# First stage of a fused block rebuilt: scale as a row, shift as a column, groups of 256 tokens

**Profile.** How to read it: one execution, slowest core, us unless ns; L and a number is a source line. 1 busy time by engine, 2 the same in 40 slices (tenths; PEclk the granted TensorE clock), 3 DMA queues, 4 the chain that set the end, 5 groups by cost and what they waited for, 6 DMA issues and landing times.

```text
span 1325.9 us, 20710 instructions
## 1 busy us (share of the span) xinstructions
PE 1254.6 (95%) x7753; PEld 1101.3 (83%) x7753; DVE 676.9 (51%) x1871; ACT 453.5 (34%) x1209; POOL 147.5 (11%) x181
## 2 busy tenths in 40 slices
PE   5488999999999999999999999999998969999996
PEld 2487999999999999999999987777775637888874
DVE  0678212110035555430013457887889547888873
ACT  1673000011101111111111138877888522434341
POOL 0122000000012112100000023413340000000000
PEclk8699999999999999999999999999999979999998
DMA  9422412121214545621214486544625384555521
GB/s 350 140 96 94 177 52 91 52 80 63 79 64 152 184 146 176 238 99 66 78 49 149 152 252 175 161 123 99 202 66 164 118 247 143 170 180 180 187 93 49
DMA packets 117068, 180.12 MB, mean 136 GB/s; under 512 B 12179, under 2 KB 86580, under 8 KB 113117
## 3 DMA queue, kind: packets, MB, share of 16 engines
q1 hardware_dynamic: 105430, 138.63, 32.7%
q0 software_dynamic: 11552, 40.36, 9.3%
HBM read 119.57 MB, written 59.51 MB: 135 GB/s over the span
## 4 chain that ended last, share of the span: by engine, by line
PE 85%; DVE 9%; DMA 3%; issue 1%; ACT 1%; SPq 1%; POOL 0%; DVEq 0%; ACTq 0%
PE psum L1024 22%; PE psum L1025 22%; PE psum L1026 22%; PE psum L1167 5%; PE psum L1192 5%; PE psum L1178 5%; DVE h_lo L1559 2%; DMA ada_w<-w_ada 2%; PE psum L1201 1%; DVE h_f L1555 1%; PE psum L1234 1%; PE psum L1087 1%; DVE logits L1843 1%; PE psum L1265 1%; PE psum L979 1%
## 5 line engine op out<-in xcount | busy, mean ns | idle before, releaser
L1024 PE MATMUL psum<-h_hi,w_hi 128*128 128x416 f32 (+1 forms) x1200 | 425.5, 355 | 15.6 <-DVE h_f L1607 10.3
L1025 PE MATMUL psum<-h_lo,w_hi 128*128 128x416 f32 (+1 forms) x1200 | 420.5, 350 | 0.0
L1026 PE MATMUL psum<-h_hi,w_lo 128*128 128x416 f32 (+1 forms) x1200 | 418.8, 349 | 0.0
L1024 PEld LDWEIGHTS psum<-h_hi,w_hi 128*128 128x128 f32 x1200 | 226.3, 189 | 23.4 <-issue 17.2
L1025 PEld LDWEIGHTS psum<-h_lo,w_hi 128*128 128x128 f32 x1200 | 226.4, 189 | 1.3
L1026 PEld LDWEIGHTS psum<-h_hi,w_lo 128*128 128x128 f32 x1200 | 226.2, 188 | 1.3
L1447 ACT ACTIVATE probs<-logits,stats 128x256 f32<-128x256 f32 (+1 forms) x352 | 160.7, 458 | 51.9 <-DVE stats L1843 51.4
L1772 DVE COPY main<-psum 128x416 f32<-128x416 f32 (+1 forms) x70 | 39.5, 581 | 160.0 <-PE psum L1026 160.0
L1024 PE MATMUL psum<-wo_hi,y_hi 128*128 128x512 f32 x288 | 116.8, 406 | 3.7 <-DVE y_lo L1940 3.7
L1026 PE MATMUL psum<-wo_hi,y_lo 128*128 128x512 f32 x288 | 114.3, 397 | 0.0
L1025 PE MATMUL psum<-wo_lo,y_hi 128*128 128x512 f32 x288 | 114.1, 396 | 0.0
(11 more groups left out here) (257 smaller groups left out, 1524.0 us busy)
## 6 DMA issues: line engine op xcount, KB each, us to landing
w_raw<-w_tiles POOLq DMA_DIRECT2D x30, 512.0 KB, 5.1
mix_dram<-o_st POOLq DMA_DIRECT2D x36, 264.0 KB, 3.7
mix_in<-mix_dram SPq DMA_DIRECT2D x16, 594.0 KB, 4.0
gate_dram<-main SPq DMA_DIRECT2D x9, 1024.0 KB, 3.9
qk_dram<-main SPq DMA_DIRECT2D x9, 1024.0 KB, 5.6
ada_w<-w_ada SPq DMA_DIRECT2D x4, 2048.0 KB, 17.2
x_in<-x_prompt SPq DMA_DIRECT2D x16, 512.0 KB, 4.5
plain_dram<-main SPq DMA_DIRECT2D x8, 1024.0 KB, 4.0
```

The source lines that it names most:

```text
L1024: pe.matmul(out, hi, mhi, start=start, stop=False)
L1025: pe.matmul(out, hi, mlo, start=False, stop=False)
L1026: return pe.matmul(out, lo, mhi, start=False, stop=stop)
```

**Old kernel.**

- time, median of 3 runs: 1327.99 us (1325.37 to 1328.5)
- the profiled execution's own time: 1327.56 us
- its span: 1325.9 us
- TensorE busy (PE): 1254.6 us, 95%
- VectorE busy (DVE): 676.9 us, 51%
- ScalarE busy (ACT): 453.5 us, 34%
- GpSimd busy (POOL): 147.5 us, 11%

**Reference program.**

```python
mod = jnp.einsum("nd,de->ne", jax.nn.silu(c), w_ada) + b_ada      # w_ada 1024 x 3072
shift, scale, gate = jnp.split(mod[:, None, :], 3, axis=-1)
h = _rmsnorm(x, norm_g) * (1.0 + scale) + shift                   # x 2048 x 1024
z = jnp.einsum("nld,de->nle", h, w_in)                            # w_in 1024 x 3840
```

**Modification.**

- Of `w_ada`, the scale columns are loaded first and alone; `(1 + scale) * g` becomes a row, spread over all partitions by TensorE (`s_bc`), and one VectorE instruction multiplies a block of `x` by its reciprocal norm and this row, before the block is turned.
- The turned block stands in PSUM until ScalarE has copied its high part and VectorE has subtracted for its low part, each in one instruction of 1024 elements per partition. GpSimd no longer subtracts, and there is no copy of `h` in SBUF.
- The shift is not added to `h`. It is one more column beside the samples' eight, its weights loaded between the blocks of `x`; the projection of this column is a bias per feature, which is added when a tile leaves PSUM (`zb`). Tiles 0 and 1 get it in one pass over the finished tile.
- The first two tiles go in eight groups of 256 columns, the last with the sample and shift columns; PSUM banks 4 to 7 form two places for turned blocks. `x` has five buffers instead of six.
- Tiles 2 to 29 begin with the fifth group, so that the bias comes first. In tile 29 VectorE computes the samples' decode logits ahead of copying that tile's sample columns.

The core of the diff (`...` marks what is left out, above all lines taken out, which stand in the kernel before):

```diff
-TT = T + NS
+TT = T + NS + 2
 GROUP = 416
 GROUPS = [(g * GROUP, min(TT, (g + 1) * GROUP)) for g in range(5)]
+ORDER = (4, 0, 1, 2, 3)
...
+        zs9 = keep.put("zs9", [P, NT, NS + 1])
+        zs_t = zs9[:, :, 0:NS]
+        zb = keep.put("zb", [P, 2])
...
+        FIRST = 256
+        FIRST_GROUPS = [(FIRST * g, FIRST * (g + 1) if g < 7 else TT) for g in range(8)]
+        SCALE, ROWS, SAMPLES = "shift products", "shift rows", "samples"
+        TURNED = ({(0, 4): 2, (1, 1): 3}, {0: 4, 3: 5}, {0: 6, 3: 7}, {0: 8, 2: SCALE, 4: 9}, {0: 10, 2: ROWS, 4: 11},
+                  {0: 12, 2: SAMPLES, 4: 13}, {0: 14, 3: 15}, {})
+        PLACES = [0, 1] + [w for g in TURNED for w in g.values()]
+        def place(what):
+            return 4 + 2 * (PLACES.index(what) % 2)
...
+        def turned(n):
+            return psum[:, place(n):place(n) + 2, :].rearrange("p b (k t) -> p (b k) t", t=P)
...
+            sp.dma_start(c_sb[:], c_t).then_inc(c_xs_loaded, 16)
+            sp.dma_start(scale_w[0], wv[:, :, D:D + 512]).then_inc(ada_loaded[0], 16)
+            sp.dma_start(consts[:], const).then_inc(const_loaded, 16)
+            sp.dma_start(g_t[:], norm_g).then_inc(rows_loaded, 16)
+            sp.dma_start(b_mod[:], b_ada[:, D:2 * D]).then_inc(rows_loaded, 16)
+            sp.dma_start(scale_w[1], wv[:, :, D + 512:2 * D]).then_inc(ada_loaded[1], 16)
             def x_load(n):
...
+                if n >= 5:
+                    sp.wait_ge(xt_ready, n - 4)
+                sp.dma_start(x_in[n % 5][:], x_prompt[P * n:P * n + P, :]).then_inc(x_loaded[n % 5], 16)
+            for n in range(2):
                 x_load(n)
-            for dst, src in ((g_t[:], norm_g), (pool_scale_t[:], pool_scale), (conv_w_t[:], conv_w),
-                             (neg_sink[:], sink)):
+            for n in range(2, 5):
+                x_load(n)
+            sp.wait_ge(mod_mm, 2)
+            sp.dma_start(b_late, b_ada[:, 0:2 * D].rearrange("n (a c) -> n a c", c=512)).then_inc(late_loaded, 16)
+            sp.wait_ge(setup_ready, 2)
+            sp.dma_start(xs_in[0:NS, :], x_sample).then_inc(c_xs_loaded, 16)
...
+            for n in range(5, 16):
                 x_load(n)
+                if n in (6, 8):
+                    j = (n - 6) // 2
+                    sp.dma_start(shift_w[j], wv[:, :, 512 * j:512 * j + 512]).then_inc(ada_loaded[2 + j], 16)
...
-                sp.wait_ge(bank_free[4], t + 1)
+                if ts < 2:
+                    sp.wait_ge(bias_added, ts + 1)
+                else:
+                    sp.wait_ge(bank_free[ORDER[-1]], t + 1)
...
+            def place_free(what):
+                i = PLACES.index(what) - 2
+                if i < 0:
+                    pe.wait_ge(s_ready, 1)
+                    return
+                last = PLACES[i]
+                if last == SCALE:
+                    pe.wait_ge(mod_copied, 4)
+                elif last == ROWS:
+                    pe.wait_ge(xs_ready, 1)
+                elif last == SAMPLES:
+                    pe.wait_ge(hs_ready, 1)
+                else:
+                    pe.wait_ge(h_ready, last + 1)
             def x_tile(n):
                 pe.wait_ge(xn_ready, n + 1)
-                if n >= 2:
-                    pe.wait_ge(xt_copied[n % 2], n // 2)
+                place_free(n)
                 for k in range(KD):
-                    m = pe.transpose(psum[:, 4 + 2 * (n % 2) + k // 4, (k % 4) * P:(k % 4 + 1) * P],
-                                     x_in[n % 6][:, k * P:(k + 1) * P], ident)
+                    m = pe.transpose(psum[:, place(n) + k // 4, (k % 4) * P:(k % 4 + 1) * P],
+                                     x_in[n % 5][:, k * P:(k + 1) * P], ident)
                 m.then_inc(xt_ready, 1)
             def strips(n, w):
...
                                       start=(r == 0), stop=(r == 1))
                 return m
...
+            def scale_row(j):
                 pe.wait_ge(mod_copied, j + 1)
...
+                pe.matmul(bank(2 + j), consts[:, C_SELP:C_SELP + P], scale_part[:, 512 * j:512 * j + 512],
+                          start=False, stop=True).then_inc(s_mm, 1)
+            def shift_products():
+                place_free(SCALE)
+                for j in range(2):
+                    pe.wait_ge(ada_loaded[2 + j], 16)
+                    strips(place(SCALE) + j, shift_w[j]).then_inc(mod_mm, 1)
+            def shift_rows():
+                place_free(ROWS)
+                pe.wait_ge(mod_copied, 4)
+                for j in range(2):
+                    m = pe.matmul(psum[0:NS + 1, place(ROWS) + j, :], consts[:, C_SUM:C_SUM + NS + 1],
+                                  shift_part[:, 4 * j:4 * j + 4, :], start=True, stop=True)
+                m.then_inc(xs_mm, 1)
+            def samples():
+                place_free(SAMPLES)
+                pe.wait_ge(xs_ready, 1)
+                for k in range(KD):
+                    m = pe.transpose(psum[:, place(SAMPLES), (NS + 1) * k:(NS + 1) * (k + 1)], xs_in[:, k * P:(k + 1) * P],
+                                     ident[0:NS + 1, 0:NS + 1])
+                m.then_inc(xs_turned, 1)
             pe.wait_ge(c_ready, 1)
...
+            pe.wait_ge(ada_loaded[0], 16)
+            strips(0, scale_w[0]).then_inc(mod_mm, 1)
+            pe.wait_ge(const_loaded, 16)
+            pe.wait_ge(rows_loaded, 16 * 2)
+            for k in range(KD):
+                m = pe.transpose(psum[:, 4 + k // 4, (k % 4) * P:(k % 4 + 1) * P], g_t[:, k:k + 1].broadcast_to([P, P]), ident)
+            m.then_inc(s_mm, 1)
+            for j in range(2):
+                pe.matmul(bank(2 + j), consts[0:NS + 1, C_SELP:C_SELP + P], b_mod[:, 512 * j:512 * j + 512],
+                          start=True, stop=False)
+            scale_row(0)
+            pe.wait_ge(ada_loaded[1], 16)
+            strips(1, scale_w[1]).then_inc(mod_mm, 1)
+            scale_row(1)
+            for n in range(2):
...
                 x_tile(n)
...
+            pe.wait_ge(s_ready, 3)
+            for j in range(2):
+                m = pe.matmul(psum[0:NS + 1, 2 + j, :], consts[:, C_SUM:C_SUM + NS + 1], scale_part[:, 512 * j:512 * j + 512],
+                              start=True, stop=True)
+            m.then_inc(xs_mm, 1)
...
             def first_two(g, k, t):
...
+                c0, c1 = FIRST_GROUPS[g]
                 m = three(bank(2 * (g % 2) + t, c1 - c0), w_hi[t][:, k, :], w_lo[t][:, k, :],
                           h_hi[:, k, c0:c1], h_lo[:, k, c0:c1], k == 0, k == KD - 1)
...
             def first_group(g):
                 if g == 0:
-                    pe.wait_ge(w_ready, 2)
-                    pe.wait_ge(mod_done, 1)
+                    pe.wait_ge(w_ready, 1)
+                    pe.wait_ge(h_ready, 2)
+                    for t in range(2):
+                        if t:
+                            pe.wait_ge(w_ready, 2)
+                        for k in range(KD):
+                            first_two(g, k, t)
+                            if (t, k) in TURNED[0]:
+                                x_tile(TURNED[0][t, k])
+                    return
+                if g == 1:
+                    pe.wait_ge(xs_scaled, 1)
+                if g >= 2:
+                    for t in range(2):
+                        pe.wait_ge(first_free[t], g - 1)
+                pe.wait_ge(h_ready, 2 * g + 2)
+                if g == 7:
                     pe.wait_ge(hs_ready, 1)
...
                     for t in range(2):
                         for k in range(KD):
                             first_two(g, k, t)
...
                 for k in range(KD):
                     for t in range(2):
                         first_two(g, k, t)
-                    if k in X_AFTER:
-                        x_tile(X_TILES[g + 1][X_AFTER.index(k)])
+                    what = TURNED[g].get(k)
+                    if what == SCALE:
+                        shift_products()
+                    elif what == ROWS:
+                        shift_rows()
+                    elif what == SAMPLES:
+                        samples()
+                    elif what is not None:
+                        x_tile(what)
...
-                for g, (c0, c1) in enumerate(GROUPS):
+                for at, g in enumerate(ORDER):
+                    c0, c1 = GROUPS[g]
                     pe.wait_ge(bank_free[g], t)
...
+            def high_part(n):
+                act.wait_ge(xt_ready, n + 1)
+                nc.scalar.copy(h_hi[:, :, x_at(n)], turned(n)).then_inc(h_hi_ready, 1)
+            def first_evac(g):
+                c0, c1 = FIRST_GROUPS[g]
+                act.wait_ge(first_done, 2 * g + 2)
+                if g == 0:
+                    act.wait_ge(xs_scaled, 2)
+                nc.scalar.copy(main[1][:, c0:c1], bank(2 * (g % 2) + 1, c1 - c0)).then_inc(first_free[1], 1)
...
+            scale_copy(0)
+            act.wait_ge(const_loaded, 16)
+            nc.scalar.activation(small[:, 51:52], eps, ACT.Sqrt)
```

(228 more changed lines are left out.)

189 lines of the change are left out of this document (42 added, 147 removed).

**Estimate beforehand.** TensorE was taken to become the limit of the first two tiles' groups: 31 us start + 63 + 8 put tile 2 at 102, or 103 us with the last copies, saving 29 us: 1299 us, range 1287 to 1312.

**Effect.** The edit saved 1.4% of the run time.

The changed kernel took 1308.87 us (median of 4, 1306.67 to 1309.53) against 1326.68 us for the kernel before beside it: a ratio of 0.986, 95% interval 0.9847 to 0.9872, or 17.8 us. The profiled execution took 1308.55 us, with a span of 1306.5 us.

What follows compares the result with a forecast made beforehand.

Steps and rivals of the forecast that it cites:

- The start: Before the first product: with two weight transfers instead of four first, the first product comes at 31 us, not 62.
- the weights of the modulation: At the start: the two weight transfers that come first, with the constants, end near 17 us.
- work for 14 us: Between weights and first product: strips, copy, row product, scale, one norm, transposes, two blocks' high and low parts, about 14 us.
- TensorE as the limit of the groups: First two tiles: TensorE needs 8.1 us per group, VectorE and ScalarE some 6 us, so TensorE becomes the limit.
- The rival: First two tiles: a block's steps run serially, 12.5 us a group, tile 2 at 135, kernel 1331 us; chance slower 0.03.
- 63 us of products and turns: First two tiles on TensorE: seven groups at 8.1 us and the last at 6.4.
- The term for shift and samples: TensorE's extra work for shift and samples before tile 2: 3 us.
- Waits and slow clock: TensorE's slow clock and waits before tile 2: 3 us.
- Two more columns in 28 tiles cost under 1 us: Tiles 2 to 29: the two added columns cost under 1 us in all.
- The last tile's reordering stays hidden: Last tile: its reordering stays hidden behind its products; no separate size given.

**Why the prediction was right on the side and in range, and too high in the gain.**

Forecast were 1299 us in a range of 1287 to 1312, a gain of 29 us; measured were 1308.87 us, inside the range near its upper end, a gain of 17.8 us. The main cause of the outcome is the earlier start of the first two tiles' products: 32.07 us instead of 62.39.

- **The start (forecast 31 us): held, by a path that was not named.** Two weight transfers instead of four, and two blocks instead of four before the first product, were named as its reasons. Putting the shift weights back ahead of the blocks moved the first product to 43.5 us and the kernel to 1320.4; turning four blocks first moved them to 41.5 us and 1316.7. These two account for 11.4 and 9.4 of the 30.3 us, if they add up. The rest was not tried alone; by the chains it lies in the way from weights to blocks, without the affine pass per feature and the samples. The forecast let everything wait for the weights of the modulation (17 us; used from 17.9) and then work for 14 us. But the chain that ended last runs through the projection's weights, which landed at 26.2 us: ScalarE split them and squared another block before it copied the high part of block 0, which stood turned from 26.0 to 28.5 us. Of the 14.2 us between, 2.5 were thus a wait that the forecast didn't have, and it is partly luck that the number is so close (32.07). A transfer was priced a little high: 7 us each, against 5.7 for each of the two put back.
- **TensorE as the limit of the groups: held, but the stretch was sized 4 us short.** TensorE was busy in 68.5 of the 73.2 us from the first product to the gate product. The prediction read the groups of the kernel before as advancing at the speed of VectorE and ScalarE; TensorE was busy in 60.6 of 67.9 us there, so it was nearly the limit already. The rival, the steps of a block one after another at 12.5 us a group (the steps named add up to 12.0), did not come about: the eight groups took 73.2 us in all, not 96 to 100. Forecast were 63 us of products and turns and 6 us beside them. Products came every 0.12 us instead of 0.13, so that products and turns fill about 58.5 us (an estimate from that spacing and 0.87 us for a block's turns). The term for shift and samples, 3 us, measured 6.0: 3.6 for the strips (the products with the shift's weights), 1.8 for the rows (their sums), 0.6 for the samples' turns. Waits and slow clock, 3 us, are what is left, about 8.7: TensorE stood for 4.7 us of the stretch, once for 1.2 us behind the samples' sum on VectorE, after which a block's eight turns took 1.88 us instead of 0.88, at a mean granted clock of 0.67 between 80 and 84 us. Hence tile 2 began at 107.2 us, not 103.
- **"Two more columns in 28 tiles cost under 1 us": failed, at 5.0 us.** The columns themselves are as cheap as said: with them, but with rows 8256 bytes apart, the 28 tiles took 654.40 us against 654.26 before the change. What was missed is that `h` is stored with its rows as long as its columns are many, so that the added columns moved every row: 8232 bytes apart instead of 8224. With the rows 8232 bytes apart the tiles took 659.25 us; with 8256 bytes the kernel took 1302.1 us. The converse holds too: the kernel before, with its rows 8232 bytes apart, took 657.47 us for these tiles and 1331.0 us in all.
- **The kind of distance: settled in part.** At 8240 bytes, a multiple of 16, the tiles took 655.70 us, so most of the loss goes away there and the rest (1.3 us) at 8256, a multiple of 64; a multiple of 32 alone was not tried in the changed kernel. The cause behind it is argued, not shown. The Trainium skill, "Advanced Engine Details and Errata", SBUF Cachelines, says that SBUF has cachelines of 16 bytes; the 8232 bytes are 514.5 such lines, so every second row would begin inside one. The traces agree as to 16 bytes, and show that 16 alone is not the whole. Why the same distance cost 3.2 us in the kernel before and 4.85 in the changed one stays open; the start of `h` also moved between them, by 416 bytes.
- **The last tile's reordering stays hidden: held.** Its decode work ends before the tile does (tables done at 762.8 us, attention from 766.4). With the columns copied first, as in the other tiles, the kernel took 1322.3 us, 13.4 more.

So of 30.3 us at the start, 5.4 were spent in the stage itself, 5.0 on the row distance, and 0.5 behind; by the spans 19.4 us remain. The 5.4 us are, by estimates from the spacing of TensorE's instructions, 6.0 for shift and samples, 1.7 for the turns of two more blocks that now fall into the stretch and 1.4 for the products of the smaller groups, less 3.7 of waits and slow clock. The last 0.5 was not looked into, since that stage varies more than this between runs that leave it alone.

**What to carry to other kernels.**

When a column is added to an operand that a hot loop reads, look at the distance between its rows as well as at the work: here padding 2058 to 2064 elements was worth 4.85 us of TensorE time, more than a quarter of the whole gain, without a product less. A start that moves earlier is worth what the stage behind it doesn't take back: here TensorE was busy in 68.5 of the 73.2 us behind it, so 11.4 us at the start were 11.5 us in the kernel, and each piece of work that the new order gave TensorE there, as the 6.0 us for shift and samples, came off the gain. And when an instruction that waits for the end of a tile stands in an engine's program, move what doesn't need it ahead: in the last tile this was worth 13.4 us.

**What the runs showed of the hardware that was not expected.**

- The spacing of TensorE's products depends a little on where the rows of the moving operand lie. For 28 tiles of 120 products each, at row distances of 8232, 8240 and 8256 bytes, the changed kernel took 659.25, 655.70 and 654.40 us; four runs at 8232 bytes agreed to 0.01 us.
- VectorE and GpSimd slowed each other. With the columns first, beside GpSimd's copies, six table instructions took 3.96 us instead of 1.67, a product of two SBUF tiles 2.28 us instead of 1.35, and the copy of GpSimd that met this product 2.23 us, where its neighbours took 1.08. A reduction kept its 1.35 us, and the copies beside the tables took 1.09 to 1.16 us. The amount that the DMA moved doesn't explain it: 262 to 305 GB/s here, and 303 to 308 GB/s where the changed kernel ran the same instructions without GpSimd's copies. The Trainium skill, "SBUF — State Buffer", Who interferes with whom, says that VectorE's two-port modes and its instructions with two SBUF inputs contend with GpSimd (these with its reads of SBUF), and that on trn2 its reductions never do; the trace agrees on the product and the reduction, and on the tables if they ran in such a mode, which no row names.
- The granted clock fell where TensorE had stood. With the columns first, TensorE ran out of work near 769 us and waited until 779.6 us; the busy time by stretches (us; PE, PEld, DVE, ACT and POOL busy; PEclk, DMA) shows the clock:

```profile
768.00:772.00 4.00, 1.11 (x8) 0.70 (x8) 3.96 (x3) 1.02 (x1) 4.00 (x4) 1.00 0.96 262
772.00:776.00 4.00, 0.00 (x0) 0.00 (x0) 3.77 (x5) 0.00 (x0) 4.00 (x4) 0.72 1.05 277
776.00:780.00 4.00, 0.40 (x2) 0.43 (x4) 3.97 (x16) 1.20 (x6) 1.28 (x2) 0.50 1.21 305
```

At 0.50, the 1.2 GHz level, the next eight score products took 2.08 us, against 1.06 us in the changed kernel. So this wait of 10.5 us cost more than itself.
